# An RG-LRU stage put in another order: x projection, gates, gate projection, with float32r gates

## The chip, the cores and the metric

The kernel runs on one core of a Trainium2 chip. The metric is the device time of one launch in microseconds (us), as the median of several runs. Where a trace is quoted, it is one execution recorded by the hardware profiler; its time line starts at the first instruction. The engines are TensorE (PE; PEld is its weight load), VectorE (DVE), ScalarE (ACT), GpSimd (POOL) and SyncE (SP, which issues DMAs). They run their own instruction streams and meet only at semaphores.

## What the reference computes

One step of a two-layer trunk over 1024 latent and 128 context tokens with 1024 features. Layer 0 mixes with retention and a gated MLP, layer 1 with a bidirectional RG-LRU; each layer ends in a squared-ReLU MLP. The change is in layer 1, where the reference does this:

```
gate_in, x_in = split(h @ lru_w_in)                 # two projections, 1024 -> 1024 each
xc  = conv of 4 taps over x_in, plus bias           # per feature
for both directions:
    r  = sigmoid(block_diag(xc, wa) + ba)           # 8 blocks of 128 x 128
    ig = sigmoid(block_diag(xc, wx) + bx)
    log_a = -8 * r * softplus(-lam);  a = exp(log_a)
    h_t = a * h_(t-1) + sqrt(1 - a*a) * ig * xc     # a scan over the tokens
mix = (gelu(gate_in) * (h_f + flip(h_b))) @ lru_w_out
```

## The kernel before

Features lie on the 128 partitions and the 1152 tokens along the free dimension. The RG-LRU is done in eight blocks b of 128 features; nothing passes from one block to the next except the engines and their buffers. A block has, in the names used here and below:

- **X(b)** and **G(b)**, the x projection and the gate projection, one *unit* of weights each. A unit is 8 tiles of 128 features, each in three float32r passes (high part times high part, high weight times low input, low weight times high input) over three banks of 384 columns: 72 matmuls. GpSimd *splits* the weights of a unit into the high part w_hi (a CAST) and the low part w_lo (a subtraction) in two slots; it begins when the unit that used the slot before is done.
- **the convolution** on VectorE: it reads X(b) out of PSUM times rstd into xin (L1559 to L1563), ScalarE adds a bias in place (L1097), then four taps build xc (L1572, L1574).
- **gates 0 to 3** on TensorE (L862): a and x gate forward, a and x gate backward, each one float32 matmul of three banks, which the trace shows as six records. ScalarE reads each with a sigmoid (L1107) into rate_f, gated_f, rate_b, gated_b.
- **the decays** on VectorE and ScalarE: Exp and Tanh (L1113, L1114), three VectorE operations per direction (L1604, L1607, L1609), a square root (L1117).
- **the products** gated * xc on GpSimd (L545), the multiplications and **scans** on VectorE (L1616, L1624), the read of G(b) (L1267, L1270, "output gate"), its gelu on ScalarE (L1122), the sum of both directions and the product into mix (L1634, L1637).

PSUM holds two sets of three banks; units and gates take them in turn (take_set), and each must be read out before the set is taken again: gate 2 waits for the sigmoid of gate 0, gate 3 for that of gate 1.

TensorE runs X(b), G(b), gates of b. VectorE, in the loop's iteration b, runs the decays of b, then the convolution of b+1, then the multiplications and scans of b with the output gate of b+1 between them. ScalarE's first sigmoid of a direction waits until the scan of the block before has released rate (the semaphore scanned). After the eighth block comes the output projection: its first two units go over the tiles 0 to 6 of mix, and over tile 7 (LATE) when that is there. Each tile needs a high part h_hi and a low part h_lo: here VectorE makes h_hi for tiles 0 to 6 ahead of the last block's decays (L1598), and GpSimd h_lo for tiles 2 to 6 (L538).

Of the kernel before, what the change touches and what calls it, by code (L numbers as in the profile page):

```python
# [27 lines left out]
F32 = mybir.dt.float32  # L28
# [77 lines left out]
DVE_LOW = 2  # L106
# [21 lines left out]
def build(nc, a):  # L128
    with ExitStack() as ctx:
# [74 lines left out]
        work = [tile_at(6, "work_f"), tile_at(7, "work_b")]  # L204
        LPAD, RPAD = 2, 1
# [16 lines left out]
        mask = sb("mask", [HEADS, P])  # L222
        q_rows = sb("q_rows", [2, P])
        q_dec = sb("q_dec", [2, P])
        bs_all = sb("bs_all", [HEADS, P])
        wsT = sb("wsT", [HEADS, P])
# [85 lines left out]
        xc_ready = sem("xc_ready")  # L312
        gate_landed = sem("gate_landed")
# [86 lines left out]
        def _(sp):  # L400
# [93 lines left out]
            with sp.Fori(0, KT) as b:  # L494
                load_unit(b, BLK_UNITS, AT_MIX[1].units, cols(a["lru_w_in"][0], b * P + D_MODEL))
                load_unit(b, BLK_UNITS, AT_MIX[1].units + 1, cols(a["lru_w_in"][0], b * P))

                sp.wait_ge(mini_done, at(b, BLK_MINIS, AT_MIX[1].minis))
                for d in range(2):
                    for j, name in enumerate(("lru_gate_a_w", "lru_gate_x_w")):  # L500
                        src = a[name][0, d, ds(b, 1)].rearrange("a c d -> (a c) d")
                        sp.dma_start(gate_w[:, 2 * d + j, :], src).then_inc(gate_landed, 16)
            out_proj(1, a["lru_w_out"][0])
# [16 lines left out]
        def _(pool):  # L520
# [18 lines left out]

            def block_products(b, last):  # L540

                pool.wait_ge(xc_ready, b + 2)
                for d in range(2):
                    item_out(pool, b, BLK_ITEMS, AT_MIX[1].items + 3 + 2 * d)
                    pool.tensor_tensor(gated[d][:], gated[d][:], xc[:], ALU.mult).then_inc(gated_ready, 1)  # L545
                if last:
                    pool.wait_ge(h_ready, H_MIX[1] + DVE_LOW)
                    for k in range(DVE_LOW, KT - 1):
                        low_part(k)
# [4 lines left out]
            with pool.Fori(1, first) as i:  # L554
                split(i, 0)
                split(i, 1)
            with pool.Fori(0, KT - 1) as b:
# [12 lines left out]
        def _(pe):  # L570
# [204 lines left out]
            def out_proj(l):  # L775
# [3 lines left out]
                spans = ((order[:KT - late], True), (order[KT - late:], False))  # L779
                for tiles, early in spans:  # L780
                    for c in range(2):
                        if early:
                            take_set(None, 0, I + c)
                            pe.wait_ge(split_done, U + c + 3)

                        def tile_ready(n):
                            if c == 0:
                                pe.wait_ge(h_ready, H_MIX[l] + n + (1 if early else KT - late + 1))

                        mm = three_passes((I + c) % 2, tiles, parts(w_hi, U + c, KT), parts(w_lo, U + c, KT), h_hi, h_lo,  # L790
                                          first=early, last=not early, before=tile_ready)
                        if not early:
                            mm.then_inc(unit_done, 1)
# [58 lines left out]
            def lru_block(b):  # L852
                waits = norm_waits(2) if isinstance(b, int) else (None, None)
                project(b, BLK_ITEMS, I1, BLK_UNITS, U1, *waits).then_inc(unit_done, 1)
                project(b, BLK_ITEMS, I1 + 1, BLK_UNITS, U1 + 1).then_inc(unit_done, 1)
                for j in range(4):
                    s = take_set(b, BLK_ITEMS, I1 + 2 + j)
                    if j == 0:
                        pe.wait_ge(gate_landed, at(b, 64, 64))
# [848 lines left out]
```

## Time and profile before

| what | us |
|---|---|
| median of 3 runs | 2735.11 (2728.86 to 2736.41) |
| the profiled execution | 2731.88 |
| its span, first to last instruction | 2730.1 |
| TensorE busy in the span | 2609.2 (96%) |
| VectorE, ScalarE, GpSimd busy | 1641.1, 666.3, 699.7 |
| RG-LRU: first X to the first matmul of the third unit of the output projection | 1430.0 to 1808.5 |

The mean granted clock of TensorE in the span is 0.98 of full speed; in the RG-LRU stage it falls below that in every block. An engine's busy share says little of a stage that is shorter or longer by its waits; the stage is therefore read by its chain of waits and by the time lines of its engines.

### The profile page before, as it was taken

The page shows a single profiled execution, that of the slowest core. Times are in us where ns is not written, and L with a number is a line of the kernel's source. Part 1 is how long each engine was busy: PE and PEld are TensorE (multiplying, and loading weights), DVE is VectorE, ACT ScalarE, POOL GpSimd, SP SyncE. Part 2 cuts the span into 40 slices and gives each one's busy share as a digit, 9 for nine tenths or more (in the row PEclk, how much of TensorE's full clock was granted, in tenths as well). Part 3 has the DMA queues.
Part 4 walks back from the last instruction along what each step waited for, and adds up shares of the span by engine and source line. Part 5 has one row for each costly group of instructions (what it writes and reads, how often), then busy time and mean ns, then how long its engine had stood idle before and what let it go on. Part 6 is the DMA issues. An engine that isn't in the chain of part 4 may idle for free.

```text
span 2730.1 us, 39975 instructions
## 1 busy us (share of the span) xinstructions
PE 2609.2 (96%) x14730; PEld 2524.3 (92%) x14730; DVE 1641.1 (60%) x3056; ACT 666.3 (24%) x1016; POOL 699.7 (26%) x395
## 2 busy tenths in 40 slices
PE   7999999899999999999999889789999999999998
PEld 4999999899999999999998778678999999999997
DVE  5878778548567567567586777855433443442444
ACT  5323323232001001001044544423110110110113
POOL 0221212222222222222223323432222232222321
PEclk9999999999999999999999989899999999999998
DMA  6422222312222222222222101121111111111111
GB/s 235 146 70 69 82 67 71 124 47 66 63 81 69 64 82 69 61 85 69 62 73 104 38 21 36 59 77 31 47 39 42 43 38 46 38 44 41 38 46 70
DMA packets 259139, 181.18 MB, mean 66 GB/s; under 512 B 9205, under 2 KB 253685, under 8 KB 258166
## 3 DMA queue, kind: packets, MB, share of 16 engines
q1 hardware_dynamic: 257924, 169.99, 20.4%
q10 hardware_dynamic: 1138, 10.21, 1.0%
q8 instruction: 43, 0.70, 0.1%
q14 instruction: 34, 0.28, 0.0%
HBM read 165.48 MB, written 14.69 MB: 66 GB/s over the span
## 4 chain that ended last, share of the span: by engine, by line
PE 85%; DVE 9%; issue 3%; ACT 2%; DMA 0%; ACTq 0%; DVEq 0%; POOL 0%; POOLq 0%; SPq 0%
PE psum L588 80%; PE psum L862 2%; DVE mod_sum L1228 2%; DVE work_f L1624 1%; DVE h_lo L1254 1%; DVE sumsq L1197 1%; PE mod_psum L613 1%; DVE x L1275 1%; PE psum L668 1%; DVE sumsq L1260 1%; DVE h_hi L1598 1%; DVE mod_sum L1223 0%; DVE s_bwd L1474 0%; PE psum L743 0%; ACT rate_f L1107 0%
## 5 line engine op out<-in xcount | busy, mean ns | idle before, releaser
L588 PE MATMUL psum<-h_hi,w_hi 128*128 128x384 f32 (+1 forms) x2880 | 682.0, 345 | 36.4 <-DVE h_lo L1254 25.6
L531 POOL CAST w_hi<-w_raw 128x1024 fp32r<-128x1024 f32 x184 | 193.5, 1052 | 1886.9 <-PE psum L588 1041.1
L588 PE MATMUL psum<-h_lo,w_hi 128*128 128x384 f32 (+1 forms) x2880 | 666.1, 340 | 0.0
L588 PE MATMUL psum<-h_hi,w_lo 128*128 128x384 f32 (+1 forms) x2880 | 663.7, 339 | 0.0
L588 PEld LDWEIGHTS psum<-h_hi,w_hi 128*128 128x128 f32 x2880 | 520.2, 191 | 48.7 <-issue 23.3
L1275 DVE SCALAR_TENSOR_TENSOR x<-psum,mod,x 128x768 f32<-128x768 f32 (+2 forms) x432 | 238.5, 610 | 476.8 <-PE psum L588 476.8
L588 PEld LDWEIGHTS psum<-h_lo,w_hi 128*128 128x128 f32 x2880 | 524.4, 190 | 0.0
L588 PEld LDWEIGHTS psum<-h_hi,w_lo 128*128 128x128 f32 x2880 | 521.3, 190 | 0.0
L533 POOL TENSOR_TENSOR w_lo<-w_raw,w_hi 128x1024 fp32r<-128x1024 f32 x184 | 445.6, 2422 | 14.7
L978 ACT ACTIVATE relu<-relu,bias 128x384 f32<-128x384 f32 x128 | 72.0, 610 | 1211.1 <-DVE relu L1326 1211.1
L588 PE MATMUL psum<-hid_hi,w_hi 128*128 128x384 f32 x1536 | 351.8, 336 | 2.8 <-DVE x L1275 2.8
L588 PE MATMUL psum<-hid_lo,w_hi 128*128 128x384 f32 x1536 | 348.8, 334 | 0.0
L588 PE MATMUL psum<-hid_hi,w_lo 128*128 128x384 f32 x1536 | 348.6, 334 | 0.0
L1228 DVE SCALAR_TENSOR_TENSOR mod_sum<-mod_raw,cond,mod_sum 128x128 f32<-128x128 f32 x1120 | 320.0, 354 | 11.5 <-DMA mod_raw<-in_mod_w 2.5
L588 PEld LDWEIGHTS psum<-hid_hi,w_hi 128*128 128x128 f32 x1536 | 271.6, 188 | 5.8 <-issue 4.6
L588 PEld LDWEIGHTS psum<-hid_lo,w_hi 128*128 128x128 f32 x1536 | 273.8, 188 | 0.0
L588 PEld LDWEIGHTS psum<-hid_hi,w_lo 128*128 128x128 f32 x1536 | 273.6, 188 | 0.0
L1323 DVE COPY bias<-psum 128x2 f32<-128x2 f32 x64 | 10.2, 159 | 361.2 <-PE psum L588 360.5
L1331 DVE TENSOR_TENSOR relu<-relu 128x384 f32<-128x384 f32 x192 | 217.7, 1184 | 0.0
L986 ACT ACTIVATE hid_hi<-relu 128x384 fp32r<-128x384 f32 x192 | 93.3, 525 | 96.3 <-DVE relu L1331 96.3
L862 PE MATMUL psum<-xc,gate_w 128*128 128x384 f32 x192 | 81.1, 582 | 34.4 <-ACT rate_f L1107 34.1
L862 PEld LDWEIGHTS psum<-xc,gate_w 128*128 128x128 f32 x192 | 43.2, 231 | 68.8 <-ACT rate_f L1107 39.0
(223 smaller groups left out, 1886.7 us busy)
## 6 DMA issues: line engine op xcount, KB each, us to landing
w_raw<-in_mlp_w SPq DMA_DIRECT2D x128, 512.0 KB, 4.0
mod_raw<-in_mod_w SPq DMA_DIRECT2D x160, 256.0 KB, 2.9
w_raw<-in_ab_w_in SPq DMA_DIRECT2D x24, 512.0 KB, 4.5
x_spill<-x ACTq DMA_DIRECT2D x2, 4608.0 KB, 13.9
w_raw<-in_lru_w_in SPq DMA_DIRECT2D x16, 512.0 KB, 4.1
x<-x_spill SPq DMA_DIRECT2D x2, 2880.0 KB, 9.6
x_rows<-in_x_sample SPq DMA_DIRECT2D x8, 512.0 KB, 7.4
scale_raw<-in_mod_w SPq DMA_DIRECT2D x8, 512.0 KB, 14.4
```

What stands on the lines that cost most here:

```text
L531: pool.tensor_copy(w_hi[:, s, :], w_raw[:, s, :]).then_inc(hi_done, 1)
L533: pool.tensor_tensor(w_lo[:, s, :], w_raw[:, s, :], w_hi[:, s, :].bitcast(F32), ALU.subtract).then_inc(split_done, 1)
L588: mm = pe.matmul(psum[:, s, c, 0:end - c * CH], w, v[:, k, c * CH:end], start=(first and n == 0 and w is hi[k] and v is in_hi), stop=(last ...
L613: last = pe.matmul(dst, mod_sum[:, c % 2, n, :], ones[:, 0:1], start=True, stop=True)
L668: last = pe.matmul(psum[0:2, s, c, :], cond[:, :, k], weights(k)[:, c * 512:(c + 1) * 512], start=(k == 0), stop=(k == KT - 1))
L862: last = pe.matmul(psum[:, s, c, 0:CH], gate_w[:, j, :], xc[:, c * CH:(c + 1) * CH], start=True, stop=True)
L978: act.activation(relu[:, t], relu[:, t], ACT.Relu, bias=bias[:, j, 0:1]).then_inc(relu_ready, 1)
L986: act.activation(hid_hi[:, j, t], relu2[:, t], ACT.Copy).then_inc(hid_part_hi, 1)
L1197: dve.tensor_tensor(sumsq[:], sumsq[:], square(n, k)[:], ALU.add).then_inc(sq_added, 1)
L1228: op = dve.scalar_tensor_tensor(out=total, in0=w, scalar=s, in1=total, op0=ALU.mult, op1=ALU.add)
L1275: last = dve.scalar_tensor_tensor(out=dst, in0=src, scalar=mod[:, l, gate + k, c:c + 1], in1=dst, op0=ALU.mult, op1=ALU.add)
L1331: dve.tensor_tensor(relu2[:, t], relu[:, t], relu[:, t], ALU.mult).then_inc(relu2_ready, 1)
```

## The change

TensorE now runs X(0) ahead of the loop, and in iteration b X(b+1), the gates of b, G(b). The gates are no longer float32 matmuls: xc is split into xc_hi (a ScalarE copy) and xc_lo (a VectorE subtraction), gate_w into gate_hi and gate_lo (GpSimd), and a gate is nine float32r matmuls. VectorE's iteration starts with the convolution of b+1 in place of the decays of b; its first tap moves to ScalarE (conv_start), ahead of the sigmoids there. A second buffer xc_next takes the convolution; ScalarE copies it to xc_hi and xc after the square roots (take_xc). In the output projection ScalarE makes all of h_hi, GpSimd h_lo for tiles 0 to 4, VectorE the rest, and TensorE goes through the early tiles with both units in turn at each tile. In the diff load_gates is SyncE's, split_gates and the loop behind it GpSimd's, the first lru_block TensorE's, conv_start, take_xc and the second lru_block ScalarE's, and xc_low and the third VectorE's.

```diff
+            def load_gates(b):
...
+            load_unit(None, 0, U1, cols(a["lru_w_in"][0], D_MODEL))
+            with sp.Fori(0, KT - 1) as b:
+                load_unit(b, BLK_UNITS, U1 + 1, cols(a["lru_w_in"][0], b * P + (P + D_MODEL)))
+                load_gates(b)
+                load_unit(b, BLK_UNITS, U1 + 2, cols(a["lru_w_in"][0], b * P))
...
+            def split_gates(b):
+                pool.wait_ge(gate_landed, at(b, 64, 64))
+                pool.wait_ge(mini_done, at(b, BLK_MINIS, AT_MIX[1].minis))
+                pool.sem_inc(passed, 1)
+                pool.tensor_copy(gate_hi[:], gate_w[:]).then_inc(gate_hi_done, 1)
+                pool.wait_ge(gate_hi_done, b + 1)
+                for d in range(2):
+                    last = pool.tensor_tensor(gate_lo[d][:], gate_w[:, 2 * d:2 * d + 2, :], gate_hi[:, 2 * d:2 * d + 2, :].bitcast(F32),
+                                              ALU.subtract)
+                last.then_inc(gate_split, 1)
...
             with pool.Fori(0, KT - 1) as b:
+                split_gates(b)
                 split(b + first, 0)
                 split(b + first, 1)
                 block_products(b, False)
+            split_gates(KT - 1)
             split(first + KT - 1, 0)
+            block_products(KT - 1, True)
             split(first + KT - 1, 1)
-            block_products(KT - 1, True)
+            for k in range(POOL_LOW):
+                low_part(k)
...
-            def lru_block(b):
-                project(b, BLK_ITEMS, I1, BLK_UNITS, U1, *waits).then_inc(unit_done, 1)
-                project(b, BLK_ITEMS, I1 + 1, BLK_UNITS, U1 + 1).then_inc(unit_done, 1)
+            def lru_block(b, last_block):
+                o = 0 if last_block else 1
+                if not last_block:
+                    project(b, BLK_ITEMS, I1 + 1, BLK_UNITS, U1 + 1).then_inc(unit_done, 1)
                 for j in range(4):
+                    s = take_set(b, BLK_ITEMS, I1 + 1 + o + j)
                     if j == 0:
-                        pe.wait_ge(gate_landed, at(b, 64, 64))
-                        pe.wait_ge(xc_ready, b + 2)
-                    for c in range(BANKS):
-                        last = pe.matmul(psum[:, s, c, 0:CH], gate_w[:, j, :], xc[:, c * CH:(c + 1) * CH], start=True, stop=True)
+                        pe.wait_ge(gate_split, b + 1)
+                        pe.wait_ge(xc_lo_ready, b + 1)
+                    hi, lo = gate_hi[:, j, :], gate_lo[j // 2][:, j % 2, :]
+                    for w, v in ((hi, xc_hi), (hi, xc_lo), (lo, xc_hi)):
+                        for c in range(BANKS):
+                            last = pe.matmul(psum[:, s, c, 0:CH], w, v[:, c * CH:(c + 1) * CH],
+                                             start=(w is hi and v is xc_hi), stop=(w is lo))
                     last.then_inc(mini_done, 1)
+                project(b, BLK_ITEMS, I1 + 5 + o, BLK_UNITS, U1 + 1 + o).then_inc(unit_done, 1)
...
+            def conv_start(i, n):
...
+                act.wait_ge(xin_ready, b + 1)
+                if n:
+                    act.wait_ge(xc_copied, b)
+                    act.wait_ge(xc_lo_ready, b)
+                for start, end, row in ((0, LAT, 0), (LAT, TOK, CTX0)):
+                    last = act.activation(xc_next[:, start:end], xin[:, row:row + end - start], ACT.Identity,
+                                          bias=col(par, b + R_CONVB), scale=col(par, b + R_CONVW))
+                last.then_inc(xc_first, 1)
+            def take_xc(i, n):
+                act.wait_ge(xc_ready, at(i, 1, n + 2))
+                if n:
+                    act.wait_ge(gated_ready, at(i, 2, 2 * n))
+                act.activation(xc_hi[:], xc_next[:], ACT.Copy).then_inc(xc_hi_ready, 1)
+                act.activation(xc[:], xc_next[:], ACT.Copy).then_inc(xc_copied, 1)
             def lru_block(b, last_block):
+                if not last_block:
+                    conv_start(b, 1)
...
-                    conv_bias(b, 1)
+                    take_xc(b, 1)
...
+            def xc_low(i, n):
+                dve.wait_ge(xc_hi_ready, at(i, 1, n + 1))
+                dve.tensor_tensor(xc_lo[:], xc_next[:], xc_hi[:].bitcast(F32), ALU.subtract).then_inc(xc_lo_ready, 1)
...
             def lru_block(b, last_block):
+                if not last_block:
+                    convolution(b, 1)
                 for d in range(2):
                     dve.wait_ge(tanh_ready, at(b, 2, d + 1))
...
-                if not last_block:
-                    convolution(b, 1)
                 for d in range(2):
+                    if d == 1:
+                        if not last_block:
+                            xc_low(b, 1)
+                        output_gate(b, 0 if last_block else 1)
                     dve.wait_ge(root_ready, at(b, 2, d + 1))
...
```

On ScalarE the loop's iteration before starts with the sigmoids (L1107), which wait for the scan of the block before; xin's bias (L1097) comes at its end. Of the kernel before:

```order
L1106 ISA [waits scanned]
L1107 ISA [waits mini_done]
L1107 ACT_TABLE_LOAD
L1107 ACTIVATE rate_f<-psum,par 128x1152
L1106 REGISTER_ALU
L1107 ISA [waits mini_done]
L1107 ACTIVATE gated_f<-psum,par 128x1152
```

Of the changed kernel, the start of the same iteration:

```order
L1136 ACTIVATE xin<-xin,bias 128x1024 [waits read_out_1]
L1136 ACTIVATE xin<-xin,bias 128x128
L1138 REGISTER_ALU
L1140 REGISTER_ALU [waits xin_ready]
L1143 ISA [waits xc_lo_ready,xc_copied]
L1143 ACTIVATE xc_next<-xin,par 128x1024
L1143 ACTIVATE xc_next<-xin,par 128x128
L1163 ISA
L1164 ISA [waits scanned]
L1165 ISA [waits mini_done]
L1165 ACT_TABLE_LOAD
L1165 ACTIVATE rate_f<-psum,par 128x1152
```

The bias and the first tap of the next block now stand ahead of the sigmoids of this one, and wait (read_out_1) for VectorE's read of X(b+1).

On VectorE, the kernel before has between the scans of the two directions only the multiplication, since the output gate stands ahead of the forward scan:

```order
L1267 COPY bias<-psum 128x2 [waits gelu_ready]
L1270 TENSOR_TENSOR gate_raw<-psum,sumsq 128x1152
L1624 ISA [waits dve_step]
L1624 SCALAR_TENSOR_TENSOR work_f<-rate_f,par,gated_f 128x1024
L1624 SCALAR_TENSOR_TENSOR work_f<-rate_f,gated_f 128x128
L1616 TENSOR_TENSOR gated_b<-work_b,gated_b 128x1152 [waits gated_ready,root_ready]
```

The changed kernel, at the same place (L1677 are the scans, L1642 is xc_low, L1329 the output gate):

```order
L1677 SCALAR_TENSOR_TENSOR work_f<-rate_f,par,gated_f 128x1024
L1677 SCALAR_TENSOR_TENSOR work_f<-rate_f,gated_f 128x128
L1642 TENSOR_TENSOR xc_lo<-xc_next,xc_hi 128x1152 [waits xc_hi_ready]
L1646 REGISTER_ALU
L1647 REGISTER_ALU [waits unit_done]
L1326 COPY bias<-psum 128x2 [waits gelu_ready]
L1329 TENSOR_TENSOR gate_raw<-psum,sumsq 128x1152
L1672 TENSOR_TENSOR gated_b<-work_b,gated_b 128x1152 [waits gated_ready,root_ready]
```

The low part of xc, for which the next gates wait, and the read of G(b) now stand behind the forward scan.

## Rows read from the trace of the kernel before

**Rows 1.** Stretches: length, busy us (instructions) of each engine, TensorE's clock, DMA
```profile
1554.00:1594.60 40.60, 35.62 (x169) 30.90 (x168) 30.43 (x31) 19.84 (x18) 12.14 (x6) 0.92 0.12 32
1756.20:1811.00 54.80, 32.95 (x152) 30.78 (x153) 48.44 (x35) 17.65 (x19) 25.40 (x10) 0.85 0.24 89
```

**Rows 2.** The chain of waits in the RG-LRU: start, length, what
```profile
1540.79 4.63 DVE work_f L1624 x2
...
1546.90 1.23 ACT rate_f L1107
1548.17 6.26 PE psum L862 x12
1554.43 25.28 PE psum L588 x144
...
1710.90 6.81 PE psum L862 x12
...
1801.48 5.05 PE psum L588 x18
...
1808.52 21.54 PE psum L588 x113
```

**Rows 3.** VectorE's time line, one block: start, length, line, operation [idle before]
```profile
1465.05 0.16 DVE L1267 COPY bias<-psum 128x2 f32<-128x2 f32 x1
...
1539.45 0.16 DVE L1267 COPY bias<-psum 128x2 f32<-128x2 f32 x1 [1.91 <-PE psum L588]
...
1545.34 1.33 DVE L1616 TENSOR_TENSOR gated_b<-work_b,gated_b 128x1152 f32<-128x1152 f32 x1
...
1549.61 0.15 DVE L1631 COPY lru_last<-work_f 128x1 f32 x1
...
1559.55 1.36 DVE L1604 SCALAR_TENSOR_TENSOR work_f<-work_f,rate_f 128x1152 f32<-128x1152 f32 x1 [4.91 <-ACT rate_f L1114]
...
1565.19 1.36 DVE L1609 SCALAR_TENSOR_TENSOR work_b<-work_b 128x1152 f32<-128x1152 f32 x1
1567.19 0.16 DVE L1559 COPY bias<-psum 128x2 f32<-128x2 f32 x1 [0.64 <-PE psum L588]
...
1568.47 0.28 DVE L1563 TENSOR_TENSOR xin<-psum,sumsq 128x128 f32<-128x128 f32 x1
```

**Rows 4.** ScalarE's time line, the same block
```profile
1545.60 1.28 ACT L1107 ACT_TABLE_LOAD   x1 [13.00 <-DVE work_f L1624]
...
1554.57 1.22 ACT L1107 ACTIVATE gated_b<-psum,par 128x1152 f32<-128x1152 f32 x1 [0.83 <-PE psum L862]
...
1568.78 1.45 ACT L1097 ACTIVATE xin<-xin,bias 128x1024 f32<-128x1024 f32 x2 [1.02 <-DVE xin L1563]
```

**Rows 5.** TensorE's time line at the start of layer 0's output projection
```profile
497.60 1.16 PE L588 MATMUL psum<-h_lo,w_hi 128*128 128x384 f32 x3
498.56 1.16 PE L588 MATMUL psum<-h_hi,w_lo 128*128 128x384 f32 x3
```

**Rows 6.** Stretches of 1 us around gates 2 and 3
```profile
1546.00:1547.00 1.00, 0.00 (x0) 0.00 (x0) 0.86 (x2) 0.99 (x2) 0.00 (x0) 0.50 0.00 0
...
1553.00:1554.00 1.00, 1.00 (x6) 0.60 (x4) 0.86 (x2) 0.73 (x1) 0.00 (x0) 1.00 0.00 0
```

**Rows 7.** VectorE's time line, end of the block before the last
```profile
1755.63 0.15 DVE L1631 COPY lru_last<-work_f 128x1 f32 x1
...
1757.45 1.36 DVE L1637 TENSOR_TENSOR mix<-work_b,gelu_gate 128x1152 f32 x1
```

**Rows 8.** GpSimd's time line, a split in layer 0
```profile
488.49 1.16 POOL L531 CAST w_hi<-w_raw 128x1024 fp32r<-128x1024 f32 x1 [23.25 <-DMA w_raw<-in_ab_w_out]
489.74 2.35 POOL L533 TENSOR_TENSOR w_lo<-w_raw,w_hi 128x1024 fp32r<-128x1024 f32 x1
```

**Rows 9.** Two lines' instructions: count, ns min/median/max, first and last start
```profile
L1228 DVE SCALAR_TENSOR_TENSOR mod_sum<-mod_raw,cond,mod_sum x3: 346/1125/2508, 488.4 to 489.7; 128x128 f32<-128x128 f32 x3
...
L1624 DVE TENSOR_TENSOR_SCAN work_f<-rate_f,par,gated_f x8: 2351/4304/4307, 1501.0 to 1789.1; 128x1024 f32<-128x1024 f32 x8
```

More of the change, by code:

```diff
@@ L204, in build @@
         work = [tile_at(6, "work_f"), tile_at(7, "work_b")]
+        xc_next = tile_at(9, "xc_next")
+        xc_hi = sb("xc_hi", [TOK], mod_raw_at, F32R)
         LPAD, RPAD = 2, 1
@@ L491, in _ @@
             mlp(0)
[L494 to L496 removed]
+            U1 = AT_MIX[1].units
+            def load_gates(b):
                 sp.wait_ge(mini_done, at(b, BLK_MINIS, AT_MIX[1].minis))
@@ L778, in out_proj, with tile_ready @@
                 I, U = AT_OUT[l].items, AT_OUT[l].units
-                spans = ((order[:KT - late], True), (order[KT - late:], False))
-                for tiles, early in spans:
+                for c in range(2):
+                    take_set(None, 0, I + c)
+                for n, k in enumerate(order[:KT - late]):
+                    pe.wait_ge(h_ready, H_MIX[l] + n + 1)
                     for c in range(2):
-                        if early:
-                            take_set(None, 0, I + c)
+                        if n == 0:
                             pe.wait_ge(split_done, U + c + 3)
[L786 to L793, printed above, removed]
+                        three_passes((I + c) % 2, (k,), parts(w_hi, U + c, KT), parts(w_lo, U + c, KT), h_hi, h_lo,
+                                     first=(n == 0), last=False)
+                for c in range(2):
+                    def tile_ready(n):
+                        if c == 0:
+                            pe.wait_ge(h_ready, H_MIX[l] + n + (KT - late + 1))
+                    three_passes((I + c) % 2, order[KT - late:], parts(w_hi, U + c, KT), parts(w_lo, U + c, KT), h_hi, h_lo,
+                                 first=False, before=tile_ready).then_inc(unit_done, 1)
                 for c in range(2, KT):
@@ L1284, in out_proj @@
                 else:
-                    dve.wait_ge(h_ready, H_MIX[l] + KT - 1)
-                    low_part(KT - 1, mix[:, KT - 1, :], H_MIX[l], KT - 1, TOK)
+                    dve.wait_ge(h_ready, H_MIX[l] + POOL_LOW)
+                    for k in range(POOL_LOW, KT):
+                        low_part(k, mix[:, k, :], H_MIX[l], k, TOK)
                 def updated(k):
@@ L1565, in convolution @@
                 dve.wait_ge(xin_ready, b + 1)
-                if n:
-                    dve.wait_ge(gated_ready, at(i, 2, 2 * n))
-                for j in range(4):
+                dve.wait_ge(xc_first, b + 1)
+                for j in range(1, 4):
                     for start, end, row in runs:
                         src, w = xin[:, row + j:row + j + end - start], col(par, b + (R_CONVW + j * KT))
-                        if j == 0:
-                            last = dve.tensor_scalar(xc[:, start:end], src, w, col(par, b + R_CONVB), ALU.mult, ALU.add)
-                        else:
-                            last = dve.scalar_tensor_tensor(out=xc[:, start:end], in0=src, scalar=w, in1=xc[:, start:end],
-                                                            op0=ALU.mult, op1=ALU.add)
+                        last = dve.scalar_tensor_tensor(out=xc_next[:, start:end], in0=src, scalar=w, in1=xc_next[:, start:end],
+                                                        op0=ALU.mult, op1=ALU.add)
                         if j < 3:
@@ L1616, in lru_block @@
                     dve.tensor_tensor(gated[d][:], work[d][:], gated[d][:], ALU.mult).then_inc(dve_step, 1)
-                    multiplied = steps.done()
-                    if d == 0 and not last_block:
-                        output_gate(b, 1)
-                    after(multiplied)
+                    after(steps.done())
                     for start, end, _row in runs:
@@ L1640, in _ @@
             convolution(None, 0)
-            output_gate(None, 0)
+            xc_low(None, 0)
             dve.wait_ge(x_spilled, 32)
```

85 lines of the change are left out of this document (43 added, 42 removed).

## The prediction

> **What bounds the kernel now.** I read the share of the engines first, then the RG-LRU by stretches, then its chain of waits, then the time lines of VectorE and ScalarE in one block. Over the whole span TensorE is the bound. In an RG-LRU block it isn't full: of 40.6 us it is busy 35.6, VectorE 30.4, ScalarE 19.8, and its clock is 0.92 [rows 1]. The chain shows why [rows 2]: forward scan on VectorE (4.63), table load and sigmoid of gate 0 on ScalarE, gates 2 and 3 on TensorE (6.26), two units (25.28 for 144 matmuls, 0.1755 each), and the next scan. From one gate 2 to another, (1710.90 - 1548.17) / 4 = 40.7 us a block. The output projection then begins late: its third unit starts at 1808.52. I use this moment as the common end, since nothing behind it is changed (layer 0's output projection has the same work in another order, and its inputs come faster than TensorE uses them).
>
> **The change, part by part.**
>
> *TensorE.* A float32 gate is replaced by nine float32r matmuls, 9 x 0.1755 = 1.6 us at full clock. TensorE has 25.28 + 6.3 = 31.6 us of work in a block. If it stayed the bound, blocks would get shorter. So I ask what else a block must wait for.
>
> *The new ring.* In VectorE's iteration b the convolution of b+1 comes first, and X(b+1) can be read only when VectorE has ended block b-1. ScalarE's sigmoids of b stand behind the bias and the first tap of b+1. Gate 2 waits for gate 0's sigmoid, the decays for gate 3's, and VectorE then runs without a pause to mix of b. So one block is a single chain from VectorE's read of X(b+1) to its read of X(b+2):
>
> 1. read of X: 1567.19 to 1568.75, 1.6 [rows 3];
> 2. bias on ScalarE 1.5, first tap, priced as the same pair of operations, 1.5 [rows 4];
> 3. table load and sigmoid up to gate 2: 1545.60 to 1548.17, 2.6 [rows 2, 4];
> 4. gates 2 and 3, 18 matmuls: 5.2, see below;
> 5. gate 3's sigmoid, table load, Exp, Tanh up to the first decay: 1554.57 to 1559.55, 5.0 [rows 3, 4];
> 6. six decay operations: 1559.55 to 1566.55, 7.0 [rows 3];
> 7. forward multiplication and scan, priced as the backward ones (1545.34 to 1549.61), 4.3 [rows 3];
> 8. xc_low, priced as a two-input operation of this width, 1.3 [rows 7];
> 9. output gate: 1539.45 to the scan at 1540.79, 1.3 [rows 2, 3];
> 10. backward multiplication and scan 4.3; copies, sum, mix 1755.63 to 1758.81, 3.2 [rows 3, 7].
>
> Sum 38.8 us. Step 4: TensorE stands still for some 3 us before gate 2 (gate 1 ends near 4 us of the ring, gate 2 starts at 7.2) and for more before gate 1. Before the change it stood still from about 1543 to 1548.17, its clock was at 0.50 (1.2 GHz) by 1546, and back at 1.00 at 1553, 4.8 us after work resumed [rows 2, 6]. At the low clock three matmuls follow each other in 498.56 - 497.60 = 0.96 us [rows 5], 0.32 each. All 18 at full clock take 3.2, all at the low clock 5.8; with about 4 us of low clock, 13 x 0.32 + 5 x 0.1755 = 5.0, and 0.2 for the hand-over. The G unit behind is not in the ring: it ends at 25 us, X(b+2) at 37.5, and VectorE comes to read it later than that.
>
> *GpSimd beside VectorE.* GpSimd splits the next G when G(b) ends (25 us) and the next X when X(b+2) ends (37.5 us). At both times VectorE is in the unbroken part of the ring. The forward scan takes 2.35 alone and 4.30 in the ring of before, where a split's subtraction starts just ahead of it [rows 9]. In layer 0 three VectorE operations of 0.35 us began while a split ran; during the CAST (488.49 to 489.65) one took 1.125, during the subtraction (489.74 to 492.09) one took 2.508 [rows 8, 9]: 0.78 + 2.16 = 2.9 us lost to one split. Before, the CAST fell on reads of PSUM, and only the subtractions hit. Now two whole splits hit, 5.9 us a block. The gate split, new, has half of this work in three pieces; it starts when the product gated_b is done, about 0.9 us ahead of the decays, and I take 1.0 (between 0 and 1.7, the half of 3.4). Together 6.9; the lower bound is 0, if all slid into pauses, the upper 8.5, two whole splits of 3.4 and 1.7.
>
> The Trainium skill (SBUF — State Buffer, section "SBUF: two separate sides") says that VectorE and GpSimd share a port pair as an exclusive lock: an operation with two SBUF inputs or in a two-port mode, and a GpSimd one, hold it in turn for a whole instruction. By the full lengths that rule charges, the ports would cost the upper bound, 8.5, a block 47.3, and the kernel about 2777. The rows lose 2.9 of a split's 3.5.
>
> So a block takes 38.8 + 6.9 = 45.7 where it took 40.7.
>
> *Entry.* Before, xc(0) was ready at 1465.05 [rows 3]. Now the first tap's transfer costs 0.7, the copy to xc_hi 1.2, the port wait behind the split of X(2) 1.5, xc_low 1.3: the ring starts at 1469.8. In the first turn TensorE has just worked through gates 0 and 1, so I take gates 2 and 3 at full clock: 44.0. The seventh turn starts at 1469.8 + 44.0 + 5 x 45.7 = 1742.3, its decays 17.4 later at 1759.7.
>
> *Tail, counted from those decays.* Decays 8.0 and forward scan 7.2 with port waits, xc_low 1.3: 16.5. Gates 0 and 1 of block 7 (cold clock) 5.0; the sigmoid of gate 0, held up by its table load, ends at 22.3; gates 2 and 3 with their sigmoids let G(7) start at 25.5 and end at 38.1. On VectorE mix(6), behind one product of GpSimd, ends at 27.7; Exp and Tanh follow, the decays of block 7 run from 31.5 to 38.5, scan with one split 45.9, output gate 47.3. ScalarE does gelu(7) (1.4) before it can start on h_hi (1.2): 49.9. GpSimd's first h_lo waits for a scan and takes 2.35 x 1152 / 1024 = 2.65: 53.7. TensorE then has 16 tile passes of 9 matmuls, 25.3, and 1.8 of cold start; its first unit is done at 79.2, and the split of the third unit (1.16 + 2.35 and hand-overs, 3.7) lets it start at 82.9, which is 1842.6. Before: 1808.52. From 1801.48 to there TensorE had 18 matmuls in 5.05 and stood still [rows 2]; that the unit then starts cold is worth some 1.5 back. Net: 34.1 - 1.5 = 32.6 slower.
>
> The profiled execution took 2731.9, so the sum is 2764.5. The median of the runs is 3.2 above that execution; I forecast 2765, between the two.
>
> **The rivals.**
>
> *The port waits slide into pauses (faster).* The place is VectorE's stretch from the decays to mix. For it speaks that GpSimd is busy only 12.1 of 40.6 us [rows 1] and that VectorE waits for about 11 us of the ring, in steps 2 to 5; against it that both splits start on the end of a unit, which falls in the busy part. Then a block takes 38.8, the seventh turn starts at 1469.8 + 37.1 + 194 = 1700.9, the tail loses about 10 of its 82.9: 17.4 + 73 later is 1791.3, 17 earlier than before: 2715. It decides from where the waits cost under 2.7 a block in place of 6.9: the net of 32.6 goes over six blocks and a tail worth about 1.5 more, 4.3 each.
>
> *Half of them slide.* Then block and tail come out about as before: 2730 to 2742, no change.
>
> *The clock holds.* Gates 2 and 3 take 3.4 in each turn, 1.8 less in five turns and the tail: 2754. Against it: an idle stretch of 5 us in the block of before was enough for 0.50 [rows 6].
>
> *The clock stays low through all 18 matmuls:* 0.8 more per turn, 2771.
>
> **How the numbers follow.** Forecast 0.55, its own range 2753 to 2777 (port waits 5.5 to 8). Clock holds 0.15, clock stays low 0.08, port waits gone 0.12, half 0.10. Measurements of this kernel tell 0.3%, 8 us, from no change. Slower: 0.55 + 0.15 + 0.08 and a third of the half case, 0.81. No change: most of the half case and a little of the fast one, 0.08. Faster: 0.11. The range leaves out the fast case and some of the upper bound of the port waits: 2733 to 2783.
>
> **What would show it.** In the profile of the changed kernel: from one gate 2 to the next 45 to 47 us; TensorE waiting before gate 1 for VectorE's read of X, about 7 us, and before gate 2 for ScalarE; the granted clock of a block below 0.92; the forward scan or its neighbours, and the sum or mix, lengthened by GpSimd's splits; VectorE waiting for Tanh after the convolution. The first h_hi for the output projection comes only after gelu of block 7. I am wrong if the distance is below 41 us: then either the splits cost nothing or VectorE starts reading X as soon as TensorE has it. If it is above 47, look for waits in the decays.

## The result and the profile after

The changed kernel takes 2765.36 us (2762.67 to 2766.77, 4 runs) against 2735.51 for the kernel before in the same runs: 1.0114 times as long, 95% interval 1.0100 to 1.0128. The forecast was 2765, slower. The profiled execution has a span of 2764.5 us. Its page gives the busy time of the engines (us, share of the span, instructions):

```profile
PE 2604.4 (94%) x14826; PEld 2552.5 (92%) x14826; DVE 1667.6 (60%) x3041; ACT 712.9 (26%) x1062; POOL 757.8 (27%) x419
```

TensorE is busy 5 us less than before, so all of the 34 us by which the span has grown is time in which it waits; GpSimd has 58 us more to do.

One turn of the RG-LRU loop, from one read of X to the next, answers to [rows 1]; the two short stretches lie in gate 1 and in gate 3 and answer to [rows 6]. Columns as there: length, busy us of PE, PEld, DVE, ACT, POOL, granted clock, DMA share, GB/s.

```profile
1605.60:1649.99 44.39, 35.15 (x180) 34.30 (x180) 34.55 (x30) 24.86 (x23) 19.57 (x9) 0.85 0.10 30
...
1609.00:1610.00 1.00, 1.00 (x5) 0.94 (x3) 0.00 (x0) 1.00 (x1) 0.00 (x0) 0.50 0.00 0
...
1617.00:1618.00 1.00, 1.00 (x7) 0.98 (x6) 1.00 (x1) 0.75 (x1) 0.96 (x1) 1.00 0.00 0
```

A turn takes 44.39 us instead of some 40.7, at a mean clock of 0.85 instead of 0.92, and GpSimd is busy 19.57 us instead of 12.14. The chain of waits of the same turn, and at its end the output projection's first two units and its third, answers to [rows 2].

```profile
1605.60 0.15 DVE bias L1619
...
1611.87 1.23 ACT rate_f L1165
1613.14 5.05 PE psum L899 x18
...
1622.11 1.16 ACT rate_f L1172
1623.29 1.62 DVE work_f L1658
...
1649.99 0.15 DVE bias L1619
...
1814.73 26.97 PE psum L621 x144
...
1843.91 6.14 PE psum L621 x25
```

The two units of 144 matmuls, which stood in every turn of [rows 2], are gone from the loop's chain: it now runs from VectorE's read (L1619) over ScalarE, gates 2 and 3, ScalarE, and then along VectorE to the next read. On VectorE's time line of that turn (start, length, line, operation) one sees what each operation took; it answers to [rows 3 and 9].

```profile
1623.29 1.61 DVE L1658 SCALAR_TENSOR_TENSOR work_f<-work_f,rate_f 128x1152 f32<-128x1152 f32 x1 [5.18 <-ACT rate_f L1172]
...
1632.38 2.90 DVE L1677 TENSOR_TENSOR_SCAN work_f<-rate_f,par,gated_f 128x1024 f32<-128x1024 f32 x1
1635.21 2.55 DVE L1677 TENSOR_TENSOR_SCAN work_f<-rate_f,gated_f 128x128 f32<-128x128 f32 x1
...
1639.00 1.34 DVE L1329 TENSOR_TENSOR gate_raw<-psum,sumsq 128x1152 f32<-128x1152 f32 x1
...
1644.02 1.19 DVE L1677 TENSOR_TENSOR_SCAN work_b<-rate_b,gated_b 128x128 f32<-128x128 f32 x1
...
1645.67 2.90 DVE L1687 TENSOR_TENSOR work_b<-work_b,work_f 128x1152 f32<-128x1152 f32 x1
```

GpSimd's time line of the same stretch shows what ran beside them.

```profile
1623.65 1.86 POOL L568 TENSOR_TENSOR gate_lo_b<-gate_w,gate_hi 128x256 fp32r<-128x256 f32 x1
1630.98 2.15 POOL L551 CAST w_hi<-w_raw 128x1024 fp32r<-128x1024 f32 x1 [5.48 <-PE psum L621]
1633.22 4.26 POOL L553 TENSOR_TENSOR w_lo<-w_raw,w_hi 128x1024 fp32r<-128x1024 f32 x1
1643.61 1.32 POOL L551 CAST w_hi<-w_raw 128x1024 fp32r<-128x1024 f32 x1 [6.13 <-issue]
1645.02 2.34 POOL L553 TENSOR_TENSOR w_lo<-w_raw,w_hi 128x1024 fp32r<-128x1024 f32 x1
```

The scan of 128 columns takes 2.55 us under the first split's subtraction and ends 0.3 us after it, and the sum takes 2.90 under the second's. The first subtraction itself takes 4.26 instead of the 2.35 of [rows 8]: both engines lose by the meeting.

### The profile page after: what moved, and what is told of

It reads as the page before. It is cut to its first block, busy times and chain, and to the rows that moved or that the text cites. A ratio compares the mean times of both kernels' runs of the same rounds, so it can differ in the third digit from the quotient of the medians.

```text
span 2764.5 us, 40259 instructions
## 1 busy us (share of the span) xinstructions
PE 2604.4 (94%) x14826; PEld 2552.5 (92%) x14826; DVE 1667.6 (60%) x3041; ACT 712.9 (26%) x1062; POOL 757.8 (27%) x419
## 4 chain that ended last, share of the span: by engine, by line
PE 78%; DVE 12%; issue 6%; ACT 3%; DMA 0%; ACTq 0%; DVEq 0%; POOL 0%; POOLq 0%; SPq 0%
PE psum L621 73%; PE psum L899 2%; DVE mod_sum L1287 1%; DVE sumsq L1256 1%; DVE h_lo L1313 1%; DVE work_f L1677 1%; PE mod_psum L646 1%; DVE x L1334 1%; DVE work_b L1687 1%; PE psum L701 1%; DVE sumsq L1319 1%; DVE work_b L1658 0%; DVE work_f L1658 0%; DVE gated_f L1672 0%; DVE xc_lo L1642 0%
## 5 line engine op out<-in xcount | busy, mean ns | idle before, releaser
L551 POOL CAST w_hi<-w_raw 128x1024 fp32r<-128x1024 f32 x184 | 203.8, 1108 | 1854.0 <-PE psum L621 992.5
L621 PEld LDWEIGHTS psum<-h_hi,w_hi 128*128 128x128 f32 x2880 | 519.2, 190 | 37.5 <-issue 29.0
L553 POOL TENSOR_TENSOR w_lo<-w_raw,w_hi 128x1024 fp32r<-128x1024 f32 x184 | 458.8, 2493 | 14.7
L899 PE MATMUL psum<-xc_hi,gate_hi 128*128 128x384 f32 x96 | 34.4, 484 | 77.0 <-DVE xin L1623 36.9
L899 PEld LDWEIGHTS psum<-xc_hi,gate_hi 128*128 128x128 f32 x96 | 24.9, 286 | 83.2 <-DVE xin L1623 38.8
```

The lines of the kernel that those rows point to most:

```text
L551: pool.tensor_copy(w_hi[:, s, :], w_raw[:, s, :]).then_inc(hi_done, 1)
L553: pool.tensor_tensor(w_lo[:, s, :], w_raw[:, s, :], w_hi[:, s, :].bitcast(F32), ALU.subtract).then_inc(split_done, 1)
L621: mm = pe.matmul(psum[:, s, c, 0:end - c * CH], w, v[:, k, c * CH:end], start=(first and n == 0 and w is hi[k] and v is in_hi), stop=(last ...
L899: last = pe.matmul(psum[:, s, c, 0:CH], w, v[:, c * CH:(c + 1) * CH], start=(w is hi and v is xc_hi), stop=(w is lo))
```

## The experiments

Ratios are to the kernel before, run beside it on the same chip, with their 95% interval. "A turn" is, in each profiled execution, the mean of the six from the second read of X to the eighth; "way" the time from the first read of X to the third unit of the output projection: before the change they are 40.6 and 352.3 us. The way leaves out when the RG-LRU begins, which shifts between profiles (see the end).

| edit | median, us | ratio | a turn, us | way, us |
|---|---|---|---|---|
| changed kernel | 2765.36 | 1.0114 (1.0100 to 1.0128) | 44.0 | 385.1 |
| e1: splits of the units cut | 2733.86 | 1.0007 (0.9994 to 1.0020) | 39.7 | 355.9 |
| e2: float32 gates | 2749.50 | 1.0073 (1.0045 to 1.0101) | 41.3 | 364.1 |
| e3: gate 0's sigmoid first | 2751.27 | 1.0074 (1.0055 to 1.0094) | 42.7 | 370.7 |
| e4: X read early | 2738.66 | 1.0025 (1.0009 to 1.0041) | 39.8 | 357.4 |
| e5: TensorE kept busy | 2759.62 | 1.0100 (1.0083 to 1.0117) | 43.7 | 380.4 |
| e7: e3 and e4 | 2728.30 | 0.9992 (0.9982 to 1.0002) | 38.9 | 349.5 |
| e8: e2, e3 and e4 | 2724.60 | 0.9971 (0.9961 to 0.9980) | 37.8 | 340.9 |
| e10: one load earlier | 2756.44 | 1.0080 (1.0062 to 1.0099) | 44.3 | 377.7 |
| e6: before, output gate later | 2710.94 | 0.9926 (0.9910 to 0.9943) | 38.2 | 335.9 |
| e9: e6, Exp earlier | 2712.61 | 0.9946 (0.9930 to 0.9962) | 37.7 | 333.2 |

**e1: are the splits what VectorE waits for?**

```diff
-                split(b + first, 0)
-                split(b + first, 1)
+                no_split(b + first, 0)
+                no_split(b + first, 1)
```

> The changed kernel, where GpSimd splits only two columns of each of the 14 units that its RG-LRU loop splits; the other columns of w_hi and w_lo stay those of older units, so the block outputs are not the reference's. Theory (VectorE waits at the shared port for GpSimd's splits): in a block the forward scan's second piece falls from 2.55 to 0.4, the sum from 2.9 to 1.4, the ring from 44.4 to about 39.6 us; five turns give 4.8, one 2.5, the entry 1.5: 28 less than the changed kernel, 2737. Rival (these operations are long for another reason, such as ScalarE or TensorE working beside them): they stay as long, 2765.

It came out as the theory had it: 2733.86, 29 us less by the ratios. VectorE's time line has the forward scan and the sum at their own lengths:

```profile
1614.86 2.35 DVE L1686 TENSOR_TENSOR_SCAN work_f<-rate_f,par,gated_f 128x1024 f32<-128x1024 f32 x1
1617.12 0.40 DVE L1686 TENSOR_TENSOR_SCAN work_f<-rate_f,gated_f 128x128 f32<-128x128 f32 x1
...
1624.63 1.36 DVE L1696 TENSOR_TENSOR work_b<-work_b,work_f 128x1152 f32<-128x1152 f32 x1
```

Against these the changed kernel's two pieces of the forward scan are 0.55 and 2.15 longer, the second piece of the backward scan 0.79, the sum 1.54: 2.70 for the first split, 2.33 for the second, 5.0 in all. The mean turn is 4.2 shorter; VectorE also waits longer for ScalarE ahead of the decays (5.85 for 5.18). With the splits gone the new order is no faster than the old one: the ring without the waits for the two splits (39.7) is about as long as the old block (40.6), although the old one still holds a port wait of 1.95 in its forward scan (4.30 for 2.35 [rows 9]).

**e2: what do the float32r gates cost beside the order?** The gates are float32 matmuls again, with no split of gates or xc; the new order stays.

```diff
-                        pe.wait_ge(gate_split, b + 1)
-                        pe.wait_ge(xc_lo_ready, b + 1)
-                    hi, lo = gate_hi[:, j, :], gate_lo[j // 2][:, j % 2, :]
-                    for w, v in ((hi, xc_hi), (hi, xc_lo), (lo, xc_hi)):
...
+                        pe.wait_ge(gate_landed, at(b, 64, 64))
+                        pe.wait_ge(xc_copied, b + 1)
...
+                        last = pe.matmul(psum[:, s, c, 0:CH], gate_w[:, j, :], xc[:, c * CH:(c + 1) * CH], start=True, stop=True)
```

> The changed order with the float32 gates of before: TensorE multiplies gate_w with xc, and the splits of xc and gate_w (xc_hi, xc_lo, gate_hi, gate_lo) are gone. Theory (the order of VectorE's and ScalarE's work makes the loss, not the gates): gates 2 and 3 take 1.2 us more, xc_low's 1.25 and the gate split's port wait of 0.6 go, the ring is about 43.8 in place of 44.4, and the kernel 2760 (2753 to 2767). Rival (the float32r gates with their splits are what costs): back to 2735 or below.

The median is 10 us below what I expected, and below the range. A turn in the middle takes 41.45 (reads at 1593.42 and 1634.87), 2.9 less than in the changed kernel. Three parts were foreseen: gates 2 and 3 longer (5.83 for 5.05), no xc_low (1.25 less), no gate split on the decays (0.68 less). The fourth was not: without these pieces in between, the second split meets other work of VectorE. Two rows of VectorE and one of GpSimd show it:

```profile
1632.98 1.97 DVE L1681 TENSOR_TENSOR mix<-work_b,gelu_gate 128x1152 f32 x1
1634.87 0.15 DVE L1612 COPY bias<-psum 128x2 f32<-128x2 f32 x1
1634.94 0.94 DVE L1613 TENSOR_TENSOR xin<-psum,sumsq 128x768 f32<-128x768 f32 x1
```

```profile
1633.82 3.34 POOL L553 TENSOR_TENSOR w_lo<-w_raw,w_hi 128x1024 fp32r<-128x1024 f32 x1
```

Its CAST (1632.16 to 1633.74) costs mix 0.6, and its subtraction lasts over the reads of PSUM, which keep their 0.94. So the rest of the change makes the kernel slower without the float32r gates (1.0073), and these add 11 us by the ratios, 21 of the way's 32.8 in the profiled executions. The interval is too wide for more than "a third to two thirds".

That rest is the new order of the loop and the new output projection, and no run takes the output projection back alone. The rows bound what it can cost: the stretch from the end of the last block's forward Tanh to the third unit holds all of the output projection that delays this unit. ScalarE's row of that Tanh, before and then after:

```profile
1760.34 1.24 ACT L1114 ACTIVATE rate_f<-rate_f,lru_rate 128x1152 f32<-128x1152 f32 x1
```

```profile
1792.08 1.24 ACT L1172 ACTIVATE rate_f<-rate_f,lru_rate 128x1152 f32<-128x1152 f32 x1
```

It takes 46.9 us before (to 1808.52) and 50.6 in the changed kernel (to 1843.91), 51 in e2. So some 4 of the way's 32.8 lie in the last block's end and the output projection, and 29 ahead of it: by e2, 21.5 for the float32r gates and 7.7 for the loop's order.

**e3: the sigmoid ahead of the next block's bias and tap.** On ScalarE, gate 0's sigmoid no longer stands behind VectorE's read of the next X.

```diff
-                if not last_block:
-                    conv_start(b, 1)
                 for j in range(4):
+                    if j == 1 and not last_block:
+                        conv_start(b, 1)
```

> The changed kernel with ScalarE's bias and first tap of block b+1 put behind the sigmoid of gate 0, not ahead of it. Theory (bias and tap stand in the ring only because gate 2 waits for that sigmoid): table load and first sigmoid run while VectorE ends the block before; gate 2 follows gate 1 at once, the first decay starts 13.8 us after VectorE's read of X in place of 17.7, the ring is 40.5 in place of 44.4, the kernel 2742. Rival (the decays are held by VectorE's own taps or its amount of work): the ring stays above 43, the kernel above 2757.

Less than half of the expected gain came (42.9 us in the turn from 1601.82, 40.5 expected). The gates are done earlier, but so are the products that wait for them, and these now run during VectorE's taps. VectorE, then GpSimd:

```profile
1607.00 10.37 DVE L1630 SCALAR_TENSOR_TENSOR xc_next<-xin,par,xc_next 128x1024 f32<-128x1024 f32 x6 [3.63 <-ACT xc_next L1143]
...
1625.47 3.57 DVE L1672 TENSOR_TENSOR gated_f<-work_f,gated_f 128x1152 f32<-128x1152 f32 x1
```

```profile
1608.11 2.69 POOL L577 TENSOR_TENSOR gated_f<-gated_f,xc 128x1152 f32<-128x1152 f32 x1 [8.92 <-ACT gated_f L1165]
1611.67 3.25 POOL L577 TENSOR_TENSOR gated_b<-gated_b,xc 128x1152 f32<-128x1152 f32 x1 [0.87 <-ACT gated_b L1165]
```

The taps take 10.37 us for 7.34 in the changed kernel, where one product runs beside them and their end is not waited for (before the change, with no product beside them, 4.93). Here they end last: the first decay starts 15.5 us after the read, where 13.8 was expected. The first split now falls on the decays' end and the forward multiplication (3.57 for 1.35) in place of the scan.

**e4: X read before the copies, the sum and mix.**

```diff
+                if read_next:
+                    read_x(b, 2)
                 dve.wait_ge(scanned, at(b, 2, 4))
                 dve.tensor_copy(col(lru_last[:, 0, :], b), work[0][:, TOK - 1:TOK])
```

> The changed kernel with VectorE's read of the next X (four operations) put ahead of the copies, the sum and mix of the block; the last turn is unrolled. Theory (the 4.6 us from the copies to the end of mix stand in the ring only by the order): they move into the pause in which VectorE waits for ScalarE's bias and tap, the ring is 39.8 in place of 44.4, the kernel 2765 - 6 x 4.6 = 2737 (2730 to 2745). Rival (VectorE is bound by the amount of its work, not by the order of it): under 10 us less, above 2755.

Confirmed: 2738.66 for 2737, turns of 39.8. Reading PSUM does not wait for the split that runs then, as VectorE's row and GpSimd's show, and the sum and mix run (1599.52 to 1602.81) before the taps start (1603.00).

```profile
1597.90 0.94 DVE L1620 TENSOR_TENSOR xin<-psum,sumsq 128x768 f32<-128x768 f32 x1
```

```profile
1597.73 2.36 POOL L553 TENSOR_TENSOR w_lo<-w_raw,w_hi 128x1024 fp32r<-128x1024 f32 x1
```

**e7: both edits of the order together.**

> The changed kernel with both reorderings (ScalarE's first sigmoid ahead of bias and tap, VectorE's read of the next X ahead of copies, sum and mix). Theory (in e3 the taps, held by GpSimd's two products at the port, came to end the wait for the decays): the taps now start later and meet both products, the decays start 16.5 us after the read, the ring is 38.6 where e4 has 39.8, the kernel 2731, little below e4's 2739. Rival (the two gains add up in full): the ring is 36, 2716 or less.

2728.30 for 2731, turns of 38.9 for 38.6. The taps meet both products, as foreseen (10.40 us in the turn from 1630.41), though the first decay comes 15.5 us after the read and not 16.5. The changed kernel with these two edits is as fast as the kernel before, not faster.

**e5: is TensorE's clock worth what it seems?** Matmuls whose results nobody reads follow gates 0 and 1.

```diff
+                    if not last_block and j < 2:
+                        for n in range((34, 20)[j]):
+                            pe.matmul(mod_psum[:, 0:CH], gate_hi[:, 0, :], xc_hi[:, 0:CH], start=True, stop=True)
```

> The changed kernel with filler matmuls on TensorE in its loop: 34 behind gate 0 and 20 behind gate 1, into a PSUM bank that nothing reads, so that it does not stand still before gates 1 and 2. Theory (the clock falls in those pauses and makes gates 2 and 3 slow): its granted clock stays at 1.0 in the blocks, gates 2 and 3 with hand-over take 3.4 us in place of 5.2, the ring is 42.6 in place of 44.4, the kernel 6 x 1.8 = 11 less than the changed one, 2754. Rival (gates 2 and 3 wait for something else, or the fillers delay the gates): no less than 2762.

The clock and the turn came out as expected: granted 1.00 all through a turn, gates 2 and 3 in 3.43 instead of 5.05, 42.8 a turn. The row is a whole turn of the stretches:

```profile
1575.20:1618.00 42.80, 41.69 (x234) 40.81 (x234) 34.60 (x30) 24.84 (x25) 19.24 (x9) 1.00 0.11 31
```

The total missed by 6 us, for a reason of the experiment's own. In the first turn the sigmoid of gate 0 isn't late enough to cover the filler, and the filler is on TensorE's path:

```profile
1477.83 6.59 PE L904 MATMUL mod_psum<-xc_hi,gate_hi 128*128 128x384 f32 x34
```

That turn takes 50.3 us (reads at 1474.59 and 1524.90) instead of 44.3. The low clock thus costs 1.6 of the 44.4 us of a turn.

**e10: a load that stood behind a wait.** After the loop SyncE waits for block 6's gates before it loads block 7's, and G(7)'s weights are next in its queue.

```diff
-            load_gates(KT - 1)
             load_unit(None, 0, U1 + KT * BLK_UNITS - 1, cols(a["lru_w_in"][0], (KT - 1) * P))
+            load_gates(KT - 1)
```

> The changed kernel with one edit on SyncE's queue behind the loop: G(7)'s weights are loaded ahead of the last block's gate weights instead of behind them. In the changed kernel that load stands behind a wait for the gates of block 6, lands at some 1756 us, and GpSimd's split, both products and the gate split of the last turn come behind it, during VectorE's decays and forward scan (23.8 us from the first decay to xc_low's end, 15.1 in a turn of the loop). Theory: this is what made the tail longer than foreseen. The split of G(7) then falls on the sum as in the other turns (the last turn 44.4 instead of 42.0), the stretch from first decay to xc_low's end becomes 15 to 16 us, the third unit of the output projection starts 5 to 6 us earlier, 2759 to 2760. Rival: the stretch is long for another reason (the order of products and decays in the last turn): 2764 to 2768.

2756.44, 9 us less by the ratios, somewhat more than expected; the way is 7.4 shorter. Here are the rows of the changed kernel that had raised the question, SyncE's issues first, then GpSimd, then VectorE:

```profile
1709.23 0.38 SPq L425 DMA_DIRECT2D w_raw<-in_lru_w_in  x1
1750.03 0.34 SPq L514 DMA_DIRECT2D gate_w<-in_lru_gate_a_w  x1
...
1751.92 0.38 SPq L425 DMA_DIRECT2D w_raw<-in_lru_w_in  x1
```

```profile
1756.33 1.04 POOL L551 CAST w_hi<-w_raw 128x1024 fp32r<-128x1024 f32 x1 [30.13 <-DMA w_raw<-in_lru_w_in]
...
1760.20 3.76 POOL L577 TENSOR_TENSOR gated_f<-gated_f,xc 128x1152 f32<-128x1152 f32 x1
```

```profile
1758.02 3.44 DVE L1663 SCALAR_TENSOR_TENSOR work_f<-work_f 128x1152 f32<-128x1152 f32 x1
1761.38 3.80 DVE L1658 SCALAR_TENSOR_TENSOR work_b<-work_b,rate_b 128x1152 f32<-128x1152 f32 x1
1765.21 3.05 DVE L1661 TENSOR_SCALAR rate_b<-work_b 128x1152 f32<-128x1152 f32 x1
```

GpSimd stood 30 us before that split, and everything behind it in its order came during the decays. In e10 the same three operations take their 1.36, 1.35 and 0.76, and from the first decay to xc_low's end it is 15.7 us instead of 23.8; the last turn becomes 44.4, as expected, since the split of G(7) falls on the sum there:

```profile
1760.52 1.36 DVE L1663 SCALAR_TENSOR_TENSOR work_f<-work_f 128x1152 f32<-128x1152 f32 x1
1761.79 1.35 DVE L1658 SCALAR_TENSOR_TENSOR work_b<-work_b,rate_b 128x1152 f32<-128x1152 f32 x1
1763.18 0.76 DVE L1661 TENSOR_SCALAR rate_b<-work_b 128x1152 f32<-128x1152 f32 x1
```

**e6: the kernel before with one edit of the order.** In the old chain [rows 2] the forward scan stood behind the output gate, which waits for G. Here the output gate goes behind it: one of the change's moves, alone.

```diff
                 for d in range(2):
+                    if d == 1 and not last_block:
+                        output_gate(b, 1)
                     dve.wait_ge(root_ready, at(b, 2, d + 1))
...
-                    if d == 0 and not last_block:
-                        output_gate(b, 1)
```

> The kernel before with one thing of the change alone: VectorE's output gate of b+1 stands behind the forward scan of b, not ahead of it. Theory (the ring of before goes from the end of G(b+1) over the output gate and the forward scan to ScalarE's sigmoid of gate 0): the scan no longer waits for G, ends about 1 us after it, gates 2 and 3 start some 4.9 us after the end of G in place of 9, TensorE hardly stands still and keeps its clock, a block takes about 34 us in place of 40.7, and the kernel 2735 - 7 x 6.6 = 2690 (2680 to 2712). Rival (VectorE's own work, 30 of 40.7 us, or the port holds the block): no shorter than 38, 2717 or more.

It is faster than both kernels, 0.9926, but by 19 us and not by 45. The chain of one turn names the new ring:

```profile
1538.90 1.27 DVE gate_raw L1270
1540.17 2.06 DVE gated_b L1618
...
1544.63 2.79 DVE work_b L1623
...
1547.61 1.23 ACT rate_b L1107
...
1548.96 25.55 PE psum L588 x144
```

X(b+2) needs the PSUM set of gate 2; that is freed by the sigmoid into rate_b, which waits for the backward scan. From the read of X: taps, forward scan, output gate, backward scan, sigmoid, and 12.8 us of X: 37.46 (two of the six turns took 40.3 and 39.0, with the clock down in part of them). Of this ring, too, some 3.9 us are waits beside GpSimd: the scans' pieces of 128 columns take 1.19 and 2.77 instead of 0.40, the backward multiplication 2.12 instead of 1.35. I had reckoned with TensorE's work and the old ring only, not with the next one.

**e9: which ring bounds e6?** VectorE's own, 37.1 us, was nearly as long.

```diff
-                act.wait_ge(lru_done, b + 1)
+                act.wait_ge(both_summed, b + 1)
                 for d in range(2):
+                    if d == 1:
+                        act.wait_ge(lru_done, b + 1)
```

> The kernel before with the output gate behind the forward scan (2711), and in addition ScalarE's forward Exp and Tanh wait for the sum of both directions only, not for mix. It asks which ring bounds that kernel's turns of 37.46 us. Theory: the ring that goes through TensorE's X unit (read of X, taps, forward scan, output gate, backward scan, sigmoid rate_b, X unit of 12.7 us): the decays come 0.95 us earlier and VectorE then waits that much longer for X, 2709 to 2712. Rival: VectorE's own ring of 37.1 us is the bound: 0.95 less in six turns and in the tail, 2703 to 2705.

The theory held: five of the six turns take 37.45 to 37.5, and the time does not fall (2712.61). VectorE's decays come earlier, and it waits longer for X by that much, 1.28 us where e6 has 0.36:

```profile
1600.83 0.16 DVE L1562 COPY bias<-psum 128x2 f32<-128x2 f32 x1 [1.28 <-PE psum L589]
```

**e8: float32 gates in the mended order (e2, e3 and e4).**

> The changed kernel with three edits together: ScalarE's bias and first tap behind the sigmoid of gate 0, VectorE's read of X ahead of copies, sum and mix, and float32 gates without any splitting of gates or xc. It asks what the float32r gates cost once the order's own losses are mended (with float32r gates these two edits of the order gave 2728, 38.9 us a turn from the second read of X to the eighth). Theory: the split costs what it cost in the unmended order, 3.0 us a turn (44.4 to 41.4): a turn 36 to 36.5, 2710 to 2716. Rival: with X read early, GpSimd's second split no longer falls on the sum, so 1.7 of those 3.0 are gone already, and the longer gates (0.8) eat most of the rest: a turn 38, 2722 to 2728.

2724.60: the rival's time, but what holds the turns is not what it named. Before three of the six reads VectorE now waits 1.1 to 1.3 us for TensorE, whose float32 gates, with waits for ScalarE between them, take 11 to 13 us of a turn. These turns take 37.8 to 38.1; two of those that end without such a wait take 36.7, near what the theory had. VectorE first, then TensorE's gates 2 and 3 of the turn that ends there:

```profile
1624.63 0.16 DVE L1612 COPY bias<-psum 128x2 f32<-128x2 f32 x1 [1.30 <-PE psum L619]
```

```profile
1591.06 2.20 PE L895 MATMUL psum<-xc,gate_w 128*128 128x384 f32 x6 [0.44 <-ACT rate_f L1158]
1595.37 3.40 PE L895 MATMUL psum<-xc,gate_w 128*128 128x384 f32 x6 [2.11 <-ACT gated_f L1158]
```

In the mended order the float32r gates cost 1.1 us a turn (38.9 less 37.8) instead of 2.6 (44.0 less 41.3).

## Why the prediction came out right

The ring was right. That the time fits as closely as it does is luck: three terms in it were mis-sized, and their errors cancelled. The entry came out 2.7 us longer than predicted, the first turn 0.3 longer, the five turns behind it 9.0 shorter, the stretch to the first decay 1.3 longer and the tail 5.9 longer, 1.3 in all. From one gate 2 to the next it is 44.4 us, a little under the 45 to 47 named as a sign.

| term | predicted, us | measured, us |
|---|---|---|
| second read of X | 1469.8 | 1472.53 |
| first turn | 44.0 | 44.3 |
| a turn from there | 45.7 | 44.4, the last 42.0 |
| read of X to first decay, in the tail | 17.4 | 18.7 |
| first decay to third unit | 82.9 | 88.8 |
| third unit | 1842.6 | 1843.9 |

**The ring.** Step by step, in the turn that starts at 1605.60, predicted first: read 1.6 and 1.58; bias and tap 3.0 and 3.40; table and sigmoid 2.6 and 2.56; gates 2 and 3 5.2 and 5.18; to the first decay 5.0 and 4.97; decays 7.0 and 1.0 of port wait, and 7.60; forward multiplication and scan 4.3 and 2.9 of port wait, and 6.79; xc_low 1.3 and 1.25; output gate 1.3 and 1.34; backward 4.3 and copies, sum and mix 3.2, with 2.9 of port wait, and 5.08 + 4.64 = 9.72. The sum is 44.39 for 45.7.

**The port waits (6.9 predicted) were mis-sized.** By the differences from e1 and from the undisturbed decays they are 2.70, 2.33 and 0.68: 5.7. The second split begins while the backward scan's last piece and the one-column copies run, and only part of it falls on work that it can stop. The row of layer 0 from which I took 2.9 [rows 8, 9] had two-input operations back to back. The Trainium skill (SBUF — State Buffer, section "SBUF: two separate sides") gives an exclusive lock for whole instructions, which the lengths here bear out (the 128-column scan ends 0.3 us after the subtraction that it waits for; operations that read PSUM keep 1.34 and 0.94 beside a split, in e6 and e2); what it charges is decided by what VectorE happens to run, so its full 8.5 did not come either. In the last turn the X split is absent altogether, which makes it 42.0; I had left that out.

**The clock.** Gates 2 and 3 took 5.05 on TensorE, as forecast. The split of that time was another: the first nine matmuls at the low clock in 3.05 us, then nine in 2.0, where I had thirteen and five. The rival in which the clock holds is out by these 5.05, where it had 3.4; in e5, with 54 further matmuls, the clock held, and a turn was 1.6 shorter. The first turn was not at full clock either: 18 matmuls in 4.97. Only in the last turn did gates 2 and 3 run at 0.50 almost to their end (from 1743.91 to 1749.8) and take 6.10, as the rival of the low clock had it for every turn: that is most of the 18.7 for 17.4.

**The entry (1469.8) was mis-sized by 2.7**, of which 2.6 lie ahead of the RG-LRU: the first read of X stood at 1456.21 before and stands at 1458.80 now. I had taken everything in front as unchanged.

**The tail (82.9 from the decays) was mis-sized in one term.** I put decays, forward scan and xc_low at 16.5; they took 23.8 (1755.11 to 1778.94). The load of G(7) stood behind SyncE's wait for block 6's gates, and GpSimd's products and splits came late, onto the decays. The diff shows this order in load_gates, and I did not go through SyncE's queue at the loop's end. In e10, with that load earlier, they took 15.7.

**The rivals.** That the port waits slide into pauses, all or half of them, is out by the 5.7 us that were left of 6.9. And the price of that rival was wrong too: in e1, with nearly all of them gone, the kernel is where it was, not 17 us faster. My 38.8 without waits was near (39.7 in e1), but the tail does not shrink by 10.

**What the change set out from.** Float32r gates do shorten TensorE's work (gates 2 and 3 take 5.05 us for 5.83 in e2). It is not what a block waits for: in e2, with the longer float32 gates, the kernel is faster.

## What to carry to other kernels

When a loop is re-pipelined, write down the new ring of waits and price it before counting what the busiest engine saves; and when a wait is taken out, look for the ring that is next (e6 gave 19 us where the removed wait suggested 45). Count the engine that shares VectorE's port into every unbroken stretch of VectorE: where its work falls decides more than how much it is. Go through every queue, SyncE's too, at the loop's first and last turn, where the order is not the loop's.

## What the runs showed that I had not expected

- The loss at the shared port is mutual: GpSimd's subtraction of 128 x 1024 takes 2.35 us alone and 4.26 beside the forward scan, and its CAST 2.15 for 1.04 to 1.16.
- The one-input TENSOR_SCALAR of the decays is held up as well: 0.76 alone, 1.19 beside the gate split, 3.05 beside a product.
- The start of the RG-LRU shifts between profiles of kernels whose earlier stages are the same: the first read of X stands between 1456.47 and 1463.92 in the changed kernel and its variants, and at 1456.2 in the kernel before, e6 and e9. In e4, the latest, most of it (some 4.5 us) is there at 347 us already, in layer 0. Its cause stays open; differences of a few us between two variants in the table can't be told from it by the medians alone.
